# Attention in a hybrid encoder: two heads' scores, probabilities and outputs handled as one unit

## The chip, the cores and the metric

The kernel runs on one core of one Trainium2 chip. The metric is the device time of one execution in microseconds (us); times are medians of the runs shown. A core has a matrix engine (TensorE, PE in the profile, with its weight loads as PEld), a vector engine (VectorE, DVE), an activation engine (ScalarE, ACT), a general engine (GpSimd, POOL) and a queue engine that issues transfers (SyncE, SP). Each runs its own list of instructions in order, and they wait for each other through semaphores. TensorE writes its results into eight banks of PSUM, each of 128 partitions by 512 float32 numbers; VectorE and ScalarE read them.

## The reference, cut to what matters

Two layers of an encoder. Each normalises its rows, multiplies them by a wide weight matrix, computes four kinds of attention side by side, gates and merges them, and ends in a mixture of 16 experts. All is float32. The attention of one head for one tile of 128 queries is:

```python
s = jnp.einsum('bqhgd,bkhd->bhgqk', qblk, k, preferred_element_type=jnp.float32) * scale
p = jax.nn.softmax(s, axis=-1).astype(v.dtype)
return jnp.einsum('bhgqk,bkhd->bqhgd', p, v)
```

There are 768 tokens in two sequences: one of 256 (2 tiles of 128) and one of 512 (4 tiles). A sequence attends to itself. The branches are A (8 heads of 64, 2 key heads), B (8 heads of 96 = 64 + 32, values of 64), C (8 heads of 64, a window of the neighbouring tiles, a distance penalty and a sink), and X (4 heads of 64 over a memory of 256 keys). A and B score a query tile against 256 keys in the short sequence and 512 in the long one; C against 256 keys, or 384 in the two middle tiles of the long sequence; X against 256 always.

## The kernel before

Each engine's program is written out by hand, with semaphore waits; nothing is scheduled by a tool. A layer goes: rows and projections; branch A in two passes (`attend` for it = 0 and 1, four heads each); B in four passes of two heads, with the projection of the next pair and one column block of the C/X projection between them; C in two passes of four heads; X in one pass of four heads; then gates, output projection, routing, experts. So `attend` runs 9 times a layer and 18 times in all.

Inside `attend` the work is a list of units, `br.units`. A unit is one head and one query tile: 24 units in a pass of A, C or X and 12 in one of B, 168 a layer. Heads come in pairs; in a pair the order is short sequence head 0 (2 tiles), head 1 (2 tiles), long sequence head 0 (4 tiles), head 1 (4 tiles). A unit goes through seven steps on four engines:

- PE L1471 `scores(u)`: one matmul of the queries (64 rows of the array, 96 in B) with the window of keys into score bank u % 4. The profile shows a float32 matmul as two.
- DVE L1159 `maxima(u)`: the negated row maximum, read from the bank. In C, L1152 first adds the penalty and writes the result to `PR`, L1155 takes the maximum there, L1157 joins it with the sink.
- ACT L803 `exps(u)`: the exponential into `PR[:, u % 3]`, with the row sum (and in C the sink's exponential, L797).
- DVE L1190: the reciprocal of the row sum (in C after L1188 adds the sink).
- POOL L639 `norm_p`: the probabilities times the reciprocal, in place.
- PE L1479 `turn(u)`: transposes of the 128x128 blocks of `PR`, one for each key tile, into bank 3 or 4.
- ACT L817: the copy of that bank into `PT`, the stationary layout for the last product.

After the last tile of a head and sequence, PE L1504 (L1499 in C) `output(u)` multiplies the values with `PT`: key tile by key tile, 64 output rows for a head, head 0 in rows 0 to 63 of bank 5 or 6 and head 1 in rows 64 to 127. DVE L1177 `outputs` copies the finished pair out.

What sets the order is how the loops are written. PE issues `scores(u + 3)`, then `turn(u)`, then any `output` that came due a unit ago. ACT issues `exps(u + 2)` ahead of the copy of u. DVE waits for the exponential of u, takes its reciprocal, and then issues `maxima(u + 3)` (u + 2 in C):

```python
                    dve.reciprocal(prec[:, m], psums[:, m]).then_inc(p_rec.sem, 1)
                    if u + ahead < nu:
                        maxima(u + ahead)
```

## Time and profile before

| | |
|---|---|
| median of 3 runs | 4194.4 us (4192.86 to 4196.01) |
| span of the profiled execution (first to last instruction) | 4180.8 us |
| median less that span | 13.6 us |
| PE busy | 3603.7 us (86%) |
| DVE busy | 1949.1 us (47%) |
| ACT busy | 1800.1 us (43%) |
| POOL busy | 1069.5 us (26%) |
| mean granted TensorE clock | 0.912 of full speed |

The engines' times overlap, so they don't add up to the span. Only the span of the profiled execution is recorded. The granted clock is the share of its 2.4 GHz that TensorE was given; in a stretch at 0.5 it ran at 1.2 GHz. The 18 passes of `attend`, from the first score of a pass to the end of its last output, take 427.5 us in the first layer and 432.5 us in the second, 860 us in all or 21% of the span.

### The profile page before, as it was taken

The numbers are of one execution on the slowest core, as the hardware profiler recorded it, in microseconds if no ns is written. First come the engines' busy times: TensorE is split into PE (matmuls) and PEld (weight loads), VectorE is DVE, ScalarE is ACT, GpSimd is POOL, SyncE is SP. The second block draws the span as 40 slices with busy tenths as digits, with TensorE's granted clock in tenths as the row PEclk, the third lists the DMA queues.
The fourth block names the chain that finished last, engine by engine and source line by source line (L and its number), as shares of the span: only waits on it lengthen the run. The fifth ranks groups of instructions, "written<-read, shape, count | busy, mean of one in ns | idle before, by whom it ended". The sixth has DMA issues, their size and how long they took to land.

```text
span 4180.8 us, 54944 instructions
## 1 busy us (share of the span) xinstructions
PE 3603.7 (86%) x19108; PEld 2737.9 (65%) x19108; DVE 1949.1 (47%) x2474; ACT 1800.1 (43%) x2780; POOL 1069.5 (26%) x604
## 2 busy tenths in 40 slices
PE   5999878899999688888869998788999987888886
PEld 4835645599998455556567375456999975556554
DVE  3423346222222777776734333452222237777775
ACT  3344445311112566666533444443111135666664
POOL 0021112100000556566500201111000005666664
PEclk9988988799999799999989899788999988999998
DMA  4101000211114689989641011002111227899896
GB/s 170 43 12 34 25 18 12 87 59 58 54 45 156 213 300 305 319 304 309 235 145 33 12 39 33 4 16 94 55 51 58 97 99 256 294 318 315 303 312 219
DMA packets 317901, 575.80 MB, mean 138 GB/s; under 512 B 14656, under 2 KB 100672, under 8 KB 317664
## 3 DMA queue, kind: packets, MB, share of 16 engines
q1 hardware_dynamic: 310288, 544.85, 37.2%
q0 software_dynamic: 7472, 29.17, 3.3%
q8 instruction: 76, 1.25, 0.1%
q14 instruction: 65, 0.53, 0.0%
HBM read 539.37 MB, written 40.89 MB: 139 GB/s over the span
## 4 chain that ended last, share of the span: by engine, by line
PE 70%; issue 12%; DVE 8%; POOL 6%; ACT 2%; DVEq 1%; DMA 1%; SPq 1%; POOLq 0%; ACTq 0%
PE bank L1413 13%; PE bank L1415 13%; PE bank L1414 13%; PE bank L1620 7%; PE bank L1471 5%; PE bank L1504 5%; PE bank L1641 4%; POOL wlo_more L644 4%; PE bank L1479 3%; PE bank L1499 2%; DVE wlo_more L1022 1%; PE bank L1574 1%; POOL PR L639 1%; PE bank L1576 1%; DVE YS L1400 1%
## 5 line engine op out<-in xcount | busy, mean ns | idle before, releaser
L1413 PE MATMUL bank<-whi,hT_hi 128*128 128x256 f32 (+1 forms) x2624 | 780.4, 297 | 12.3 <-DVE hT_lo L1034 6.8
L1415 PE MATMUL bank<-whi,hT_lo 128*128 128x256 f32 (+1 forms) x2624 | 743.1, 283 | 0.0
L1414 PE MATMUL bank<-wlo,hT_hi 128*128 128x256 f32 (+1 forms) x2624 | 742.9, 283 | 0.0
L639 POOL TENSOR_SCALAR PR<-PR,prec 128x256 f32<-128x256 f32 (+2 forms) x336 | 190.8, 569 | 1380.6 <-DVE prec L1190 1380.5
L1022 DVE TENSOR_TENSOR wlo<-mraw,whi 128x2048 fp32r<-128x2048 f32 x128 | 457.6, 3576 | 132.1 <-ACT whi L718 132.1
L1413 PEld LDWEIGHTS bank<-whi,hT_hi 128*128 128x128 f32 x2624 | 504.0, 192 | 20.9 <-issue 15.9
L1414 PEld LDWEIGHTS bank<-wlo,hT_hi 128*128 128x128 f32 x2624 | 504.3, 192 | 5.0
L1415 PEld LDWEIGHTS bank<-whi,hT_lo 128*128 128x128 f32 x2624 | 503.7, 192 | 0.0
L1022 DVE TENSOR_TENSOR wlo_more<-mraw,whi_more 128x2048 fp32r<-128x2048 f32 x128 | 421.2, 3290 | 99.7 <-ACT whi_more L718 99.5
L718 ACT ACTIVATE whi_more<-mraw 128x2048 fp32r<-128x2048 f32 x192 | 367.4, 1914 | 226.6 <-PE bank L1415 226.2
L718 ACT ACTIVATE whi<-mraw 128x2048 fp32r<-128x2048 f32 x192 | 366.9, 1912 | 47.2 <-PE bank L1415 47.2
L644 POOL TENSOR_TENSOR wlo<-mraw,whi 128x2048 fp32r<-128x2048 f32 x64 | 299.7, 4683 | 340.4 <-ACT whi L718 340.3
L655 POOL COPY ig<-idxT 96x1 uint32 (+1 forms) x32 | 81.6, 2549 | 1167.4 <-DVEq L1358 1167.4
L942 ACT ACTIVATE sgb<-bank 128x256 f32<-128x256 f32 x192 | 73.6, 383 | 691.2 <-PE bank L1620 691.2
L1471 PE MATMUL bank<-KT,QT 64*128 64x256 f32 (+4 forms) x672 | 333.3, 613 | 17.0 <-ACT KT L768 17.0
L1413 PE MATMUL bank<-whi_more,xsT_hi 128*96 128x512 f32 x512 | 230.0, 449 | 135.8 <-POOL wlo_more L644 135.8
L1620 PE MATMUL bank<-wdir,oT 128*128 128x256 f32 x1344 | 321.7, 379 | 0.0
L644 POOL TENSOR_TENSOR wlo_more<-mraw,whi_more 128x2048 fp32r<-128x2048 f32 x64 | 312.9, 4896 | 11.7 <-ACT whi_more L718 11.1
L1479 PEld LDWEIGHTS bank<-ident,PR 128*128 128x128 f32 x960 | 115.4, 158 | 303.3 <-POOL PR L639 205.4
L1159 DVE TENSOR_REDUCE nmax<-bank 128x1 f32<-128x512 f32 (+1 forms) x240 | 135.3, 566 | 382.1 <-PE bank L1471 381.9
L817 ACT ACTIVATE PT<-bank 128x256 f32<-128x256 f32 (+2 forms) x336 | 156.3, 470 | 310.6 <-PE bank L1479 309.4
L1479 PE MATMUL bank<-ident,PR 128*128 128x128 f32 x960 | 202.6, 327 | 82.7 <-POOL PR L639 73.6
(210 smaller groups left out, 6309.3 us busy)
## 6 DMA issues: line engine op xcount, KB each, us to landing
mraw<-in_w_gate_up_dram SPq DMA_DIRECT2D x256, 1024.0 KB, 6.1
mraw<-in_w_down_dram SPq DMA_DIRECT2D x128, 1024.0 KB, 7.1
wraw<-in_w_in_dram SPq DMA_DIRECT2D x50, 1024.0 KB, 5.4
o_rows<-OS SPq DMA_DIRECT2D x24, 384.0 KB, 2.4
oT<-o_rows SPq DMA_DIRECT2D x2, 4608.0 KB, 15.5
wdir<-in_w_branch_dram SPq DMA_DIRECT2D x8, 1024.0 KB, 7.8
wdir<-in_w_out_dram SPq DMA_DIRECT2D x8, 1024.0 KB, 5.3
xin<-x_acc SPq DMA_DIRECT2D x2, 3072.0 KB, 21.0
```

Of the source, the lines that this page charges most:

```text
L639: pool.tensor_scalar(PR[:, u % 3, 0:n], PR[:, u % 3, 0:n], prec[:, u % 4:u % 4 + 1], 1.0, ALU.mult, ALU.mult).then_inc(p_norm.sem, 1)
L644: pool.tensor_tensor(m_lo(pos), mraw[:, pos % MSLOTS, :], m_hi(pos), ALU.subtract)\
L718: act.activation(m_hi(pos), mraw[:, pos % MSLOTS, :], ACT.Copy).then_inc(hi_made.sem, 1)
L1022: dve.tensor_tensor(m_lo(pos), mraw[:, pos % MSLOTS, :], m_hi(pos), ALU.subtract)\
L1413: pe.matmul(out, lhs_hi, rhs_hi, start=first, stop=False)
L1414: pe.matmul(out, lhs_hi, rhs_lo, start=False, stop=False)
L1415: return pe.matmul(out, lhs_lo, rhs_hi, start=False, stop=last)
L1471: pe.matmul(score_banks[u % 4][:, 0:br.window(u)[1] * P], br.q(QT, h, t), br.k(KT, u), start=True, stop=True)\
L1479: ins = pe.transpose(bank[3 + u % 2][:, k * P:(k + 1) * P], PR[:, u % 3, k * P:(k + 1) * P], ident[:])
L1504: ins = pe.matmul(bank[5 + s][r:r + HD, 0:nq], v_of(br, h, s, k, it), PT[:, br.hs(u) % 2, k, 0:nq], start=k == 0, stop=k == nk - 1)
L1620: ins = pe.matmul(bank[2 + g % 2][:, 0:CW], oT[:, 4 * b + k, t * P:(t + 1) * P], wdir[:, b // 2, kk * CW:(kk + 1) * CW], start=k == 0, sto ...
L1641: ins = pe.matmul(bank[g % 4][:, 0:CW], mT[:, k, t * P:(t + 1) * P], wdir[:, c % 2, k * CW:(k + 1) * CW], start=k == 0, stop=k == KD - 1)
```

## The change

The unit is now a pair of heads at one query tile: 12 units in a pass of A, C or X and 6 in one of B, 84 a layer. In each unit every step is done for both heads i = 0 and 1 before the semaphore is raised once:

- `scores(u)` writes head 0 to bank 0 or 2 and head 1 to bank 1 or 3, side by side. The eight banks are now one tensor, so one `tensor_reduce` reads two.
- One maximum and one reciprocal serve both heads (two columns). In C the penalty is still added by two instructions; maximum, sink and sum are one each.
- Exponentials, normalisations, transposes and copies are two of each, one after the other. `PR` has two slots of two heads where it had three of one. The transposes go to bank 4 (head 0) and bank 7 (head 1).
- `output(u)` alternates between the heads for each key tile, so that consecutive matmuls write rows 0 to 63 and rows 64 to 127.
- The look-ahead: PE issues `scores(u + 1)`, then `output(u - 1)` if due, then `turn(u)`. DVE issues `maxima(u + 1)`, then waits for the exponentials of u and takes their reciprocal. ACT issues `exps(u + 1)` ahead of the copies of u.

The diff, cut to its core; semaphore counts, sizes of small tiles and the offsets of the arena are left out:

```diff
@@ -79,9 +79,8 @@
         self.units = []
         for pair in range(heads // 2):
             for s, (t0, n) in enumerate(SEQS):
-                for h in (2 * pair, 2 * pair + 1):
-                    for t in range(t0, t0 + n):
-                        self.units.append((h, s, t, t == t0 + n - 1))
+                for t in range(t0, t0 + n):
+                    self.units.append((2 * pair, s, t, t == t0 + n - 1))
...
-        PR = take("PR", [P, 3, 512])
+        PR = take("PR", [P, 2, 2, 512])
         PT = take("PT", [P, 2, 4, 512])
...
-        bank = [ctx.enter_context(nc.psum_tensor(f"bank{i}", [P, 512], F32)) for i in range(8)]
+        banks = ctx.enter_context(nc.psum_tensor("bank", [P, 8, 512], F32))
+        bank = [banks[:, i, :] for i in range(8)]
...
-        score_banks = [bank[i] for i in (0, 1, 2, 7)]
+        turn_banks = [bank[i] for i in (4, 7)]
...
                     n = br.window(u)[1] * P
-                    pool.tensor_scalar(PR[:, u % 3, 0:n], PR[:, u % 3, 0:n], prec[:, u % 4:u % 4 + 1], 1.0,
-                                       ALU.mult, ALU.mult).then_inc(p_norm.sem, 1)
+                    for i in range(2):
+                        m = u % 4 * 2 + i
+                        ins = pool.tensor_scalar(PR[:, u % 2, i, 0:n], PR[:, u % 2, i, 0:n], prec[:, m:m + 1], 1.0,
+                                                 ALU.mult, ALU.mult)
+                    ins.then_inc(p_norm.sem, 1)
...
                     act.wait_ge(sc_max.sem, sc_max.at(l, u0 + u))
-                    if br.name == "C":
-                        src = PR[:, u % 3, 0:n]
-                        act.activation(esink[:, u % 4:u % 4 + 1], it_sink[:, h:h + 1], ACT.Exp,
-                                       bias=nmax[:, u % 4:u % 4 + 1])
-                    else:
-                        act.wait_ge(p_turn.sem, p_turn.at(l, u0 + u - 3))
-                        src = score_banks[u % 4][:, 0:n]
-                    act.activation(PR[:, u % 3, 0:n], src, ACT.Exp, bias=nmax[:, u % 4:u % 4 + 1],
-                                   accum_out=psums[:, u % 4:u % 4 + 1]).then_inc(p_exp.sem, 1)
+                    if br.name != "C":
+                        act.wait_ge(p_turn.sem, p_turn.at(l, u0 + u - 2))
+                    for i in range(2):
+                        m = slice(u % 4 * 2 + i, u % 4 * 2 + i + 1)
+                        src = bank[u % 2 * 2 + i][:, 0:n]
+                        if br.name == "C":
+                            src = PR[:, u % 2, i, 0:n]
+                            act.activation(esink[:, m], it_sink[:, h + i:h + i + 1], ACT.Exp, bias=nmax[:, m])
+                        ins = act.activation(PR[:, u % 2, i, 0:n], src, ACT.Exp, bias=nmax[:, m], accum_out=psums[:, m])
+                    ins.then_inc(p_exp.sem, 1)
                 exps(0)
-                exps(1)
                 for u, (h, s, t, last) in enumerate(br.units):
-                    if u + 2 < nu:
-                        exps(u + 2)
+                    if u + 1 < nu:
+                        exps(u + 1)
                     act.wait_ge(p_turn.sem, p_turn.at(l, u0 + u))
                     t0, _ = SEQS[s]
                     if t == t0:
-                        act.wait_ge(pv_mm.sem, pv_mm.at(l, br.hs0 + it * (2 * br.heads) + br.hs(u) - 2))
+                        act.wait_ge(pv_mm.sem, pv_mm.at(l, br.hs0 + it * br.heads + br.hs(u) - 1))
                     k0, n = br.window(u)
-                    act.activation(PT[:, br.hs(u) % 2, k0:k0 + n, (t - t0) * P:(t - t0 + 1) * P],
-                                   bank[3 + u % 2][:, 0:n * P].rearrange("p (k n) -> p k n", k=n), ACT.Copy)\
-                       .then_inc(p_ev.sem, 1)
+                    for i in range(2):
+                        ins = act.activation(PT[:, i, k0:k0 + n, (t - t0) * P:(t - t0 + 1) * P],
+                                             turn_banks[i][:, 0:n * P].rearrange("p (k n) -> p k n", k=n), ACT.Copy)
+                    ins.then_inc(p_ev.sem, 1)
...
                     dve.wait_ge(sc_mm.sem, sc_mm.at(l, u0 + u))
                     if br.name == "C":
-                        dve.wait_ge(p_turn.sem, p_turn.at(l, u0 + u - 3))
+                        dve.wait_ge(p_turn.sem, p_turn.at(l, u0 + u - 2))
                         o = (3 - (t - SEQS[s][0]) + k0) * P
-                        dve.scalar_tensor_tensor(out=PR[:, u % 3, 0:n], in0=ndist[:, o:o + n], scalar=it_slope[:, h:h + 1],
-                                                 in1=score_banks[u % 4][:, 0:n], op0=ALU.mult, op1=ALU.add)
+                        for i in range(2):
+                            dve.scalar_tensor_tensor(out=PR[:, u % 2, i, 0:n], in0=ndist[:, o:o + n],
+                                                     scalar=it_slope[:, h + i:h + i + 1],
+                                                     in1=bank[u % 2 * 2 + i][:, 0:n], op0=ALU.mult, op1=ALU.add)
                         dve.drain()
-                        dve.tensor_reduce(nraw[:, m], PR[:, u % 3, 0:n], AX.X, ALU.max, negate=True)
+                        dve.tensor_reduce(nraw[:, m], PR[:, u % 2, :, 0:n], AX.X, ALU.max, negate=True)
                         dve.drain()
-                        dve.tensor_tensor(nmax[:, m], nraw[:, m], it_nsink[:, h:h + 1], ALU.min).then_inc(sc_max.sem, 1)
+                        dve.tensor_tensor(nmax[:, m], nraw[:, m], it_nsink[:, h:h + 2], ALU.min).then_inc(sc_max.sem, 1)
                     else:
-                        dve.tensor_reduce(nmax[:, m], score_banks[u % 4][:, 0:n], AX.X, ALU.max, negate=True)\
+                        dve.tensor_reduce(nmax[:, m], banks[:, u % 2 * 2:u % 2 * 2 + 2, 0:n], AX.X, ALU.max, negate=True)\
                            .then_inc(sc_max.sem, 1)
...
-                ahead = 2 if br.name == "C" else 3
-                for u in range(ahead):
-                    maxima(u)
-                due = []
+                maxima(0)
                 for u, (h, s, t, last) in enumerate(br.units):
+                    if u + 1 < nu:
+                        maxima(u + 1)
                     dve.wait_ge(p_exp.sem, p_exp.at(l, u0 + u))
-                    m = slice(u % 4, u % 4 + 1)
+                    m = slice(u % 4 * 2, u % 4 * 2 + 2)
                     if br.name == "C":
                         dve.tensor_tensor(psums[:, m], psums[:, m], esink[:, m], ALU.add)
                         dve.drain()
                     dve.reciprocal(prec[:, m], psums[:, m]).then_inc(p_rec.sem, 1)
-                    if u + ahead < nu:
-                        maxima(u + ahead)
-                    if br.name == "A" and it == 1 and 12 <= u < 12 + NT:
-                        bc_norm(l, u - 12)
-                    if last and h % 2:
-                        due.append(u)
-                    if due and u >= due[0] + 3:
-                        outputs(due.pop(0))
-                for u in due:
-                    outputs(u)
+                    if u and br.units[u - 1][3]:
+                        outputs(u - 1)
+                    if br.name == "A" and it == 1 and u >= 9:
+                        for i in range(2):
+                            bc_norm(l, 2 * (u - 9) + i)
+                outputs(nu - 1)
...
                 def scores(u):
                     h, s, t, last = br.units[u]
-                    pe.wait_ge(p_exp.sem, p_exp.at(l, u0 + u - 4))
-                    pe.matmul(score_banks[u % 4][:, 0:br.window(u)[1] * P], br.q(QT, h, t), br.k(KT, u), start=True, stop=True)\
-                      .then_inc(sc_mm.sem, 1)
+                    pe.wait_ge(p_exp.sem, p_exp.at(l, u0 + u - 2))
+                    for i in range(2):
+                        ins = pe.matmul(bank[u % 2 * 2 + i][:, 0:br.window(u)[1] * P], br.q(QT, h + i, t), br.k(KT, u, i),
+                                        start=True, stop=True)
+                    ins.then_inc(sc_mm.sem, 1)
                 def turn(u):
                     h, s, t, last = br.units[u]
                     pe.wait_ge(p_norm.sem, p_norm.at(l, u0 + u))
-                    pe.wait_ge(p_ev.sem, p_ev.at(l, u0 + u - 2))
-                    for k in range(br.window(u)[1]):
-                        ins = pe.transpose(bank[3 + u % 2][:, k * P:(k + 1) * P], PR[:, u % 3, k * P:(k + 1) * P], ident[:])
+                    pe.wait_ge(p_ev.sem, p_ev.at(l, u0 + u - 1))
+                    for i in range(2):
+                        for k in range(br.window(u)[1]):
+                            ins = pe.transpose(turn_banks[i][:, k * P:(k + 1) * P], PR[:, u % 2, i, k * P:(k + 1) * P],
+                                               ident[:])
                     ins.then_inc(p_turn.sem, 1)
...
                     for k in range(nk):
-                        ins = pe.matmul(bank[5 + s][r:r + HD, 0:nq], v_of(br, h, s, k, it), PT[:, br.hs(u) % 2, k, 0:nq],
-                                        start=k == 0, stop=k == nk - 1)
+                        for i in range(2):
+                            ins = pe.matmul(bank[5 + s][i * HD:(i + 1) * HD, 0:nq], v_of(br, h + i, s, k, it),
+                                            PT[:, i, k, 0:nq], start=k == 0, stop=k == nk - 1)
                     ins.then_inc(pv_mm.sem, 1)
-                for u in range(3):
-                    scores(u)
-                due = []
+                scores(0)
                 for u, (h, s, t, last) in enumerate(br.units):
-                    if u + 3 < nu:
-                        scores(u + 3)
+                    if u + 1 < nu:
+                        scores(u + 1)
+                    if u and br.units[u - 1][3]:
+                        output(u - 1)
                     turn(u)
-                    for v in due:
-                        output(v)
-                    due = [u] if last else []
-                for v in due:
-                    output(v)
+                output(nu - 1)
```

PE's order in a pass of branch B, where the last output of the short sequence is issued. `KT,QT` are scores, `ident,PR` the transposes, `PT,VS` the output. Before:

```order
L1471 MATMUL bank<-KT,QT 128x512 [waits p_exp]
L1476 ISA
L1479 MATMUL bank<-ident,PR 128x128 [waits p_ev,p_norm]
L1479 MATMUL bank<-ident,PR 128x128 x3
L1504 MATMUL bank<-PT,VS 64x256 [waits p_ev]
L1504 MATMUL bank<-PT,VS 64x256
L1471 MATMUL bank<-KT,QT 128x512 [waits p_exp]
```

After, at the same place:

```order
L1470 MATMUL bank<-KT,QT 128x512 [waits p_exp]
L1470 MATMUL bank<-KT,QT 128x512
L1490 ISA [waits p_ev]
L1506 MATMUL bank<-PT,VS 64x256 [waits o_ev]
L1506 MATMUL bank<-PT,VS 64x256 x3
L1476 ISA
L1480 MATMUL bank<-ident,PR 128x128 [waits p_ev,p_norm]
L1480 MATMUL bank<-ident,PR 128x128 x7
```

The output stood behind the next unit's transposes and ahead of a score; it stands now behind a score and ahead of the transposes. A score is two matmuls, and a unit of the long sequence has eight transposes where it had four.

DVE's order at the start of a pass of B: `nmax` is the maximum, `prec` the reciprocal. Before, with the numbers of the banks:

```order
L1159 TENSOR_REDUCE nmax<-bank0 128x1 [waits sc_mm]
L1147 ISA
L1159 TENSOR_REDUCE nmax<-bank1 128x1 [waits sc_mm]
L1147 ISA
L1159 TENSOR_REDUCE nmax<-bank2 128x1 [waits sc_mm]
L1190 RECIPROCAL prec<-psums 128x1 [waits p_exp]
L1147 ISA
L1159 TENSOR_REDUCE nmax<-bank7 128x1 [waits sc_mm]
L1190 RECIPROCAL prec<-psums 128x1 [waits p_exp]
```

After (`bank` is the one tensor that holds all eight):

```order
L1166 TENSOR_REDUCE nmax<-bank 128x2 [waits sc_mm]
L1152 ISA
L1166 TENSOR_REDUCE nmax<-bank 128x2 [waits sc_mm]
L1192 RECIPROCAL prec<-psums 128x2 [waits p_exp]
L1152 ISA
```

Three maxima, each of one head, stood ahead of the first reciprocal; now two stand there, each of two heads. From then on one maximum and one reciprocal alternate in both.

## Rows read from the trace of the kernel before

**Rows 1.** The page: the chain's lines, and the copies to PT.

```profile
PE bank L1413 13%; PE bank L1415 13%; PE bank L1414 13%; PE bank L1620 7%; PE bank L1471 5%; PE bank L1504 5%; PE bank L1641 4%; POOL wlo_more L644 4%; PE bank L1479 3%; PE bank L1499 2%; DVE wlo_more L1022 1%; PE bank L1574 1%; POOL PR L639 1%; PE bank L1576 1%; DVE YS L1400 1%
...
L817 ACT ACTIVATE PT<-bank 128x256 f32<-128x256 f32 (+2 forms) x336 | 156.3, 470 | 310.6 <-PE bank L1479 309.4
```

**Rows 2.** Stretches of A, B, C, X, layer sums; after busy times clock, DMA.

```profile
196.25:266.85 70.60, 65.67 (x176) 25.41 (x176) 17.43 (x51) 28.41 (x73) 14.85 (x24) 0.78 0.02 6
...
443.40:472.87 29.47, 24.54 (x89) 11.10 (x89) 8.57 (x25) 16.89 (x38) 7.42 (x12) 1.00 0.00 1
...
680.22:738.67 58.45, 51.07 (x216) 31.26 (x216) 34.87 (x123) 27.93 (x96) 12.32 (x24) 0.77 0.02 8
756.09:807.95 51.86, 47.97 (x128) 19.88 (x128) 13.00 (x51) 23.52 (x75) 11.41 (x24) 0.70 0.37 132
sum 427.54, PE 380.56 PEld 177.79 DVE 157.52 ACT 209.30 POOL 95.40; mean PE 42.28 PEld 19.75 DVE 17.50 ACT 23.26 POOL 10.60
...
sum 432.52, PE 385.64 PEld 180.49 DVE 157.45 ACT 209.76 POOL 95.40; mean PE 42.85 PEld 20.05 DVE 17.49 ACT 23.31 POOL 10.60
```

**Rows 3.** Timeline, pass of B, 512 keys: start, length, instruction, [idle before].

```profile
586.20 0.69 POOL L639 TENSOR_SCALAR PR<-PR,prec 128x512 f32<-128x512 f32 x1 [0.94 <-DVE prec L1190]
...
586.87 0.69 DVE L1159 TENSOR_REDUCE nmax<-bank 128x1 f32<-128x512 f32 x1 [0.87 <-PE bank L1471]
...
586.95 0.66 PE L1479 MATMUL bank<-ident,PR 128*128 128x128 f32 x4
...
587.44 1.02 PE L1471 MATMUL bank<-KT,QT 96*128 96x512 f32 x2
587.48 0.15 DVE L1190 RECIPROCAL prec<-psums 128x1 f32<-128x1 f32 x1
...
588.50 0.69 DVE L1159 TENSOR_REDUCE nmax<-bank 128x1 f32<-128x512 f32 x1 [0.87 <-PE bank L1471]
```

**Rows 4.** Timeline of the pass of X, 256 keys.

```profile
782.14 0.42 DVE L1159 TENSOR_REDUCE nmax<-bank 128x1 f32<-128x256 f32 x1 [3.85 <-PE bank L1471]
...
782.48 0.15 DVE L1190 RECIPROCAL prec<-psums 128x1 f32<-128x1 f32 x1
...
782.83 0.48 POOL L639 TENSOR_SCALAR PR<-PR,prec 128x256 f32<-128x256 f32 x1 [3.86 <-DVE prec L1190]
...
783.36 0.44 PE L1479 MATMUL bank<-ident,PR 128*128 128x128 f32 x2 [0.27 <-POOL PR L639]
...
783.73 0.70 PE L1471 MATMUL bank<-KT,QT 64*128 64x256 f32 x2
...
784.47 0.42 DVE L1159 TENSOR_REDUCE nmax<-bank 128x1 f32<-128x256 f32 x1 [0.84 <-PE bank L1471]
```

**Rows 5.** Timeline of DVE in a pass of C, 256 keys.

```profile
637.30 0.48 DVE L1152 SCALAR_TENSOR_TENSOR PR<-ndist,it_slope,bank 128x256 f32<-128x256 f32 x1
...
638.65 0.16 DVE L1190 RECIPROCAL prec<-psums 128x1 f32<-128x1 f32 x1
638.82 0.48 DVE L1152 SCALAR_TENSOR_TENSOR PR<-ndist,it_slope,bank 128x256 f32<-128x256 f32 x1
```

**Rows 6.** Timeline of PE, pass of C: scores, heads 0, 0, 1, 1.

```profile
680.22 1.14 PE L1471 MATMUL bank<-KT,QT 64*128 64x256 f32 x8 [0.93 <-ACT KT L768]
```

**Rows 7.** Timeline of PE at the start of a pass of B.

```profile
568.58 1.99 PE L1471 MATMUL bank<-KT,QT 96*128 96x256 f32 x8 [1.08 <-ACT KT L768]
572.67 0.69 PE L1479 MATMUL bank<-ident,PR 128*128 128x128 f32 x2 [2.10 <-POOL PR L639]
573.15 1.91 PE L1471 MATMUL bank<-KT,QT 96*128 96x512 f32 x2
```

**Rows 8.** Timeline of PE, a pass of A: one head's output, 512 keys.

```profile
293.22 3.65 PE L1504 MATMUL bank<-PT,Z 128*64 128x512 f32 x8
```

**Rows 9.** Timeline of PE, pass of A, clock at 0.5.

```profile
224.71 2.07 PE L1471 MATMUL bank<-KT,QT 64*128 64x512 f32 x2
226.71 1.11 PE L1479 MATMUL bank<-ident,PR 128*128 128x128 f32 x4
```

More of the change, by code:

```diff
@@ L112, in q, with k @@
         return QT[(h % 2) * HD:(h % 2 + 1) * HD, h // 2, c]
-    def k(self, KT, u):
+    def k(self, KT, u, i):
         h, s, t, last = self.units[u]
+        h += i
         k0, nk = self.window(u)
@@ L124 @@
     "A": Branch("A", 2, 4, HD, 0, 0, 0, 0, 6),
-    "B": Branch("B", 4, 2, BQK, 48, 16, 4, 22, 8),
-    "C": Branch("C", 2, 4, HD, 96, 32, 8, 54, 6),
-    "X": Branch("X", 1, 4, HD, 144, 48, 12, 66, 6),
+    "B": Branch("B", 4, 2, BQK, 24, 8, 4, 22, 8),
+    "C": Branch("C", 2, 4, HD, 48, 16, 8, 54, 6),
+    "X": Branch("X", 1, 4, HD, 72, 24, 12, 66, 6),
 }
@@ L173, in build @@
         row_rt = sb("row_rt", [P, MT + NT])
-        nmax = sb("nmax", [P, 4])
-        nraw = sb("nraw", [P, 4])
-        psums = sb("psums", [P, 4])
-        esink = sb("esink", [P, 4])
-        prec = sb("prec", [P, 4])
+        nmax = sb("nmax", [P, 8])
+        nraw = sb("nraw", [P, 8])
+        psums = sb("psums", [P, 8])
+        esink = sb("esink", [P, 8])
+        prec = sb("prec", [P, 8])
         it_slope = sb("it_slope", [P, 4])
@@ L213, in build @@
         rows_region = region("rows_region", 2 * KD * NTOK * 4)
-        arena = region("arena", 93952)
+        arena = region("arena", 96000)
         small = region("small", 4352)
@@ L284, in build @@
         mraw = take("mraw", [P, MSLOTS, SLOT])
-        take("before_whi_more", [P, (93952 // 4) - (MSLOTS + 2 * (WSLOTS - 2)) * SLOT])
+        take("before_whi_more", [P, (96000 // 4) - (MSLOTS + 2 * (WSLOTS - 2)) * SLOT])
         whi_more = take("whi_more", [P, WSLOTS - 2, SLOT], F32R)
@@ L342, in build @@
         bp_ev = sig("bp_ev", 24)
-        sc_mm = sig("sc_mm", 168)
-        sc_max = sig("sc_max", 168)
-        p_exp = sig("p_exp", 168)
-        p_rec = sig("p_rec", 168)
-        p_norm = sig("p_norm", 168)
-        p_turn = sig("p_turn", 168)
-        p_ev = sig("p_ev", 168)
-        pv_mm = sig("pv_mm", 56)
+        sc_mm = sig("sc_mm", 84)
+        sc_max = sig("sc_max", 84)
+        p_exp = sig("p_exp", 84)
+        p_rec = sig("p_rec", 84)
+        p_norm = sig("p_norm", 84)
+        p_turn = sig("p_turn", 84)
+        p_ev = sig("p_ev", 84)
+        pv_mm = sig("pv_mm", 28)
         o_ev = sig("o_ev", 28)
@@ L1165, in outputs @@
                     n = it * (br.heads // 2) + (br.pair0 + h // 2)
+                    dve.wait_ge(pv_mm.sem, pv_mm.at(l, br.hs0 + it * br.heads + br.hs(u)))
+                    t0, nt = SEQS[s]
                     if br.name == "X":
-                        dve.wait_ge(pv_mm.sem, pv_mm.at(l, br.hs0 + br.hs(u)))
-                        t0, nt = SEQS[s]
                         dve.tensor_copy(oT[:, 12 + h // 2, t0 * P:(t0 + nt) * P], bank[5 + s][:, 0:nt * P])\
@@ L1486, in output @@
                     n = it * (br.heads // 2) + (br.pair0 + h // 2)
-                    if h % 2 == 0:
-                        pe.wait_ge(o_ev.sem, o_ev.at(l, 2 * n + s - 2))
+                    pe.wait_ge(o_ev.sem, o_ev.at(l, 2 * n + s - 2))
                     nq = SEQS[s][1] * P
-                    r = h % 2 * HD
                     nk = br.nkt(s)
                     if br.name == "C":
-                        for i in range(SEQS[s][1]):
-                            k0, n = br.window(u - (SEQS[s][1] - 1) + i)
-                            c = slice(i * P, (i + 1) * P)
+                        for q in range(SEQS[s][1]):
+                            k0, n = br.window(u - (SEQS[s][1] - 1) + q)
+                            c = slice(q * P, (q + 1) * P)
                             for k in range(k0, k0 + n):
-                                ins = pe.matmul(bank[5 + s][r:r + HD, c], v_of(br, h, s, k, it),
-                                                PT[:, br.hs(u) % 2, k, c], start=k == k0, stop=k == k0 + n - 1)
+                                for i in range(2):
+                                    ins = pe.matmul(bank[5 + s][i * HD:(i + 1) * HD, c], v_of(br, h + i, s, k, it),
+                                                    PT[:, i, k, c], start=k == k0, stop=k == k0 + n - 1)
                         ins.then_inc(pv_mm.sem, 1)
```

5 lines of the change are left out of this document (2 added, 3 removed).

## The prediction

> **What bounds the kernel now.** I read the page first. Most of the chain that ended last is the projections and the experts, which the change doesn't touch; of its lines, L1471, L1504, L1479, L1499 and L639 (5, 5, 3, 2 and 1%) are in `attend` [rows 1]. Then the stretches: the 18 passes take 427.5 + 432.5 = 860 us, and everything else is left alone. The granted clock differs from pass to pass: 0.78 in a pass of A, 1.00 in the best of B, 0.77 in C, 0.70 in X [rows 2].
>
> Then the timeline of a pass of B with 512 keys, at full clock. PE looks busy, but the order of DVE ties its steps into a loop. A reciprocal stands behind a maximum, that maximum waits for a score, the score stands behind transposes on PE, and these wait for the normalisation that an earlier reciprocal released. The hops: reciprocal to normalisation 0.35 us [rows 4]; normalisation to transposes 0.75 (586.20 to 586.95); four transposes to the next score 0.49; score to maximum 1.06 (587.44 to 588.50); maximum to the next reciprocal 0.61 (586.87 to 587.48) [rows 3]. The sum is 3.26 us. The maxima come 1.63 us apart, which is half: with three units of look-ahead the loop spans two units. For 256 keys the hops are 0.35, 0.53, 0.37, 0.74, 0.34, in sum 2.33 us for two units [rows 4]. In C, DVE itself is full: penalty to penalty is 1.52 us with no idle time [rows 5], 3.04 us for two units. In a cold stretch of A a unit costs PE more than the loop: 2.0 us of score [rows 9] and about 1.05 of transposes.
>
> **The change, part by part.** With one pair of look-ahead the loop still exists: `maxima(u + 1)` stands ahead of the reciprocal of u and needs `scores(u + 1)`, which PE issues behind `turn(u - 1)`, which needs the reciprocal of u - 1. It now spans one unit of two heads, so two heads again take one turn of the loop, but a turn has the work of both heads in it:
>
> - Normalisation: a second POOL instruction, +0.69 (0.48 for 256 keys) [rows 3, 4]: 1.44 and 1.01.
> - Transposes: eight for 512 keys, four for 256. At full clock one takes 0.11 (0.66 busy for four, 0.44 for two) [rows 3, 4]: 0.93 and 0.49.
> - Scores: the two heads' queries lie in rows 0 to 63 and 64 to 127. The trace shows what such neighbours do: four units of heads 0, 0, 1, 1 end in 1.14 us in C, four of B, with 96 rows, take 1.99 [rows 6, 7]. I take it that two halves run together: 1.06 and 0.74 as before. In B the second score comes after the first: 1.06 + 0.90 = 1.96.
> - Maximum: one instruction over two banks. From 0.42 for 256 and 0.69 for 512 elements [rows 3, 4] each 256 more cost 0.27: 1.15 and 0.61 to the reciprocal. Bounds: 0.61 if width were free, 1.30 as two instructions.
> - The second head's reciprocal is saved, but only one stood in a turn of the loop, so that gives nothing.
>
> The loop for two heads, at full clock: A 0.35 + 1.44 + 0.93 + 1.06 + 1.15 = 4.93 us against 3.26; 256 keys 3.20 against 2.33; B 5.83 against 3.26. In C the path from penalty to reciprocal was 1.35 [rows 5] and gets a second penalty (0.48) and a wider maximum (0.27): 0.35 + 1.01 + 0.49 + 0.74 + 2.10 = 4.69 against 3.04; with 384 keys I estimate 5.8; two thirds to one third, 5.05.
>
> ACT is hidden: in the pass of A it is busy 28.4 us for 24 units [rows 2], 2.4 us for two, with a loop of 3.2 to 4.9.
>
> Outputs: one head's 512-key output takes 3.65 us [rows 8], and in the old order it stood in the loop. Now it stands between a score and transposes, where PE waits for maximum, reciprocal and normalisation: 1.15 + 0.35 + 1.44 = 2.9 us of cover. Alternating halves of the output rows are not in the trace. Bounds: 3.65 us for a pair if they overlap, 7.3 if not; the nearest row is the overlap of the score halves [rows 6], so I take 3.65. In A the long output falls among 256-key units and shows about 2.4 us; short outputs are hidden.
>
> One pass at full clock. Head: the first transposes came 4.1 us after the first score [rows 7]; one more exponential and normalisation make 5.2 (5.6 in B and C). Last loop 2.35 (C 3.0, X 1.6), since no score follows. Tail: transposes, two copies (each near the 0.47 mean [rows 1] plus hops) and the output, 6.0 (C 5.4, X 3.8). Between them ten loops (four in B):
> A: transposes 4 x 0.49 + 6 x 0.93, scores 2 x 0.74 + 8 x 1.06, maxima 2 x 0.61 + 8 x 1.15, normalisations 3 x 1.01 + 7 x 1.44, 10 x 0.35 = 44.5. With head, last loop, tail and the 2.4: 60.5.
> B: 2.84 + 4 x 1.96 + 4 x 1.15 + (1.01 + 3 x 1.44) + 1.4 = 22.0; in all 36.0, against 29.5 for the undisturbed pass [rows 2].
> C: 10 x 5.05 + 5.6 + 3.0 + 5.4 = 64.5. X: 10 x 3.20 + 10.6 = 42.6.
> Sum of 4 A, 8 B, 4 C, 2 X: 242 + 288 + 258 + 85 = 873 us, 13 more than now.
>
> At 1.2 GHz a 512-key score costs 1.05 us more and four transposes 0.5 more [rows 3, 9], and a pair's long output 3.6. Over a whole pass: A +27 (transposes 8, scores 9.5, two outputs 7, ends 2.5), B +17.4 (3, 8.4, 3.6, ends 2.4), C +15.6, X +14. All 18 passes at half clock: 1211 us.
>
> **The clock.** This decides most. In before the clock fell where PE stood idle between short pieces of work: at the start of the pass of B it waited 2.10 us for POOL, and the next 512-key score took 1.91 us instead of 1.02 [rows 3, 7]. The clock is full where the passes of B run densely, and is 0.70 in X and 0.77 in C, where each wait of PE weighs more [rows 2]. After the change PE waits 2.9 us in every loop of 4.9. So I expect falls all along the passes, with recoveries in dense stretches: 0.70 in A and B, as X now, and 0.60 in C and X. Then A is 60.5 + 0.6 x 27 = 76.7, B 46.4, C 64.5 + 0.8 x 15.6 = 77.0, X 53.8; in all 307 + 371 + 308 + 108 = 1094, against 860: +234. The sum stands against the median, 4194.4, as the 13.6 us outside the span are unchanged: **4428 us**.
>
> The Trainium skill, "TensorE: Matmul & The Clock Gate", section "A second HAM failure mode: psum-queue depth-cycling", speaks against the change: "the PE micro-idles between MM groups frequently enough that HAM oscillates". By that rule the time would be the 4428; with the clock levels that the passes have now, it would be 4312. The wait of 2.10 us with its slow score agrees with the rule.
>
> The same skill, "TensorEngine Tiling (Array Packing)", section "Key Properties", says that different tiles can load and multiply in parallel, for columns as for rows. By that the pair's output costs 3.65; no trace here shows it for columns. The time if it fails is below.
>
> **Rivals.**
> - The clock stays where each branch has it now (about 0.79, 0.95, 0.78, 0.70). For it: dense halves of the array. Against: PE's waits grow from under 1 us to 2.9 [rows 3]. A 72, B 37.7, C 71.4, X 51: 978 us, 4312.
> - Output halves don't overlap. A's two long outputs show 3.65 us more each at full clock, twice that at half, B's one, C's and X's about half: 46 + 46 + 25 + 13 = 130 on top, 4558.
> - The other side: overlapped halves keep the clock at 2.4 GHz throughout (L1470, L1506). All passes at full clock are 873 us, 4207. It decides above a mean clock of 0.97, and the result is faster if my loops are also 2% too long; at 5% too long it gives 4165. Against it: the gaps.
> - The loop isn't what holds the passes, and PE's saved work (half the scores in A, C, X, half the outputs) moves nothing: 4190 to 4200.
>
> **How the numbers follow.** Forecast 0.55; clock as now 0.2; no overlap of outputs 0.15; full clock 0.07, half of it faster; nothing moves 0.03. The range goes from under the second case to the edge of the third and to all passes at half clock (4545): 4290 to 4545. A measurement of this kernel tells 0.2% (8 us) from no change. Faster 0.04, same 0.04, slower 0.92.
>
> **What would show it.** The timeline of B at full clock with maxima 5.8 us apart; POOL twice in a row, then eight transposes; in A two scores' matmuls starting together; PE's idle time before L1480 put down to POOL, near 3 us a unit; the granted clock of the passes of B below 0.8. Wrong if DVE's order isn't the loop (maxima closer than 4.5 us in A), if the clock holds, or if outputs take 7 us.

## The result, and the profile after

The changed kernel takes 4407.5 us (median of 4 runs, 4403.8 to 4408.0) against 4193.6 us of the kernel before in the same comparison: a ratio of 1.0509, interval 1.0494 to 1.0524. It is slower, as forecast (4428), and inside the range.

The page of the kernel after: the chain of work that ended last, its shares by line, and three groups of instructions (columns: busy us and mean ns of one, then idle time before them and what ended it):

```profile
PE bank L1411 12%; PE bank L1413 12%; PE bank L1412 12%; PE bank L1618 7%; PE bank L1470 6%; PE bank L1480 5%; PE bank L1639 4%; POOL wlo_more L648 3%; PE bank L1506 2%; POOL PR L642 2%; DVE wlo_more L1027 1%; PE bank L1572 1%; PE bank L1574 1%; DVE YS L1398 1%; PE bank L1684 1%
...
L642 POOL TENSOR_SCALAR PR<-PR,prec 128x256 f32<-128x256 f32 (+2 forms) x336 | 189.8, 577 | 1603.2 <-DVE prec L1192 1603.2
L1480 PE MATMUL bank<-ident,PR 128*128 128x128 f32 x960 | 226.5, 400 | 407.1 <-POOL PR L642 386.8
...
L1166 DVE TENSOR_REDUCE nmax<-bank 128x2 f32<-128x1024 f32 (+1 forms) x120 | 116.7, 976 | 478.8 <-PE bank L1470 478.8
```

PE waits 387 us for the normalisation on POOL ahead of the transposes, and the maxima wait 479 us for the scores: two edges of the same loop. The outputs (L1506) are 2% of the chain, where L1504 had 5% in [rows 1].

The first pass of A, of B and of C, and X, after (columns as in [rows 2]):

```profile
core 0: us, PE busy (x) PEld busy (x) DVE busy (x) ACT busy (x) POOL busy (x), PEclk, DMA share, GB/s
193.07:270.38 77.31, 48.54 (x176) 23.56 (x176) 15.05 (x27) 28.14 (x73) 14.61 (x24) 0.67 0.01 5
...
390.20:435.23 45.03, 29.29 (x89) 14.83 (x89) 7.33 (x13) 16.45 (x38) 7.29 (x12) 0.70 0.00 1
...
693.95:769.93 75.98, 38.61 (x216) 25.77 (x216) 27.24 (x75) 28.36 (x97) 12.03 (x24) 0.58 0.02 6
...
866.47:919.55 53.08, 34.91 (x128) 16.30 (x128) 10.88 (x27) 24.47 (x75) 11.17 (x24) 0.60 0.36 129
```

In the pass of A PE did its work in 48.5 us where it had 65.7 in [rows 2], at a lower clock, and still the pass is 6.7 us longer. No engine is full; all wait for each other.

One 512-key unit of B after, from its timeline:

```profile
652.00 1.97 PE L1480 MATMUL bank<-ident,PR 128*128 128x128 f32 x8 [2.95 <-POOL PR L642]
...
653.76 2.52 PE L1470 MATMUL bank<-KT,QT 96*128 96x512 f32 x4
...
656.32 1.23 DVE L1166 TENSOR_REDUCE nmax<-bank 128x2 f32<-128x1024 f32 x1 [5.93 <-PE bank L1470]
657.46 0.15 DVE L1192 RECIPROCAL prec<-psums 128x2 f32<-128x2 f32 x1
...
657.82 1.36 POOL L642 TENSOR_SCALAR PR<-PR,prec 128x512 f32<-128x512 f32 x2 [5.87 <-DVE prec L1192]
...
659.23 1.97 PE L1480 MATMUL bank<-ident,PR 128*128 128x128 f32 x8 [2.95 <-POOL PR L642]
```

From transposes to transposes it is 7.23 us for two heads, each hop behind the other; in [rows 3] two heads took 3.26. Eight transposes take 1.97 us, behind 2.95 us in which PE stood idle; at full clock they take 1.09 (filler run, below).

Over all 18 passes (each from its first score to the end of its last output) the sum is 1086.1 us against 860.0, +226.1; the rest of the span is 3320.2 against 3320.8 us. That rest lies between 3318 and 3329 us in the trace of every kernel below, so the passes carry the differences.

### The profile page after: what moved, and what is told of

Its sections match the earlier page's. It is cut to its first block, busy times and chain, and to the rows that moved or that the text cites. A ratio compares the mean times of both kernels' runs of the same rounds, so it can differ in the third digit from the quotient of the medians.

```text
span 4406.3 us, 53112 instructions
## 1 busy us (share of the span) xinstructions
PE 3496.9 (79%) x19108; PEld 2730.8 (62%) x19108; DVE 1902.9 (43%) x2042; ACT 1792.9 (41%) x2780; POOL 1066.6 (24%) x604
## 4 chain that ended last, share of the span: by engine, by line
PE 66%; issue 14%; DVE 8%; POOL 6%; ACT 2%; DVEq 1%; DMA 1%; SPq 1%; POOLq 0%; ACTq 0%
PE bank L1411 12%; PE bank L1413 12%; PE bank L1412 12%; PE bank L1618 7%; PE bank L1470 6%; PE bank L1480 5%; PE bank L1639 4%; POOL wlo_more L648 3%; PE bank L1506 2%; POOL PR L642 2%; DVE wlo_more L1027 1%; PE bank L1572 1%; PE bank L1574 1%; DVE YS L1398 1%; PE bank L1684 1%
## 5 line engine op out<-in xcount | busy, mean ns | idle before, releaser
L1480 PE MATMUL bank<-ident,PR 128*128 128x128 f32 x960 | 226.5, 400 | 407.1 <-POOL PR L642 386.8
L1480 PEld LDWEIGHTS bank<-ident,PR 128*128 128x128 f32 x960 | 165.8, 204 | 533.9 <-POOL PR L642 505.0
L1166 DVE TENSOR_REDUCE nmax<-bank 128x2 f32<-128x1024 f32 (+1 forms) x120 | 116.7, 976 | 478.8 <-PE bank L1470 478.8
L1470 PE MATMUL bank<-KT,QT 64*128 64x256 f32 (+4 forms) x672 | 268.8, 739 | 17.2 <-ACT KT L772 17.2
L1618 PEld LDWEIGHTS bank<-wdir,oT 128*128 128x128 f32 x1344 | 241.3, 190 | 25.7
```

The lines of the kernel that those rows point to most:

```text
L1166: dve.tensor_reduce(nmax[:, m], banks[:, u % 2 * 2:u % 2 * 2 + 2, 0:n], AX.X, ALU.max, negate=True)\
L1470: ins = pe.matmul(bank[u % 2 * 2 + i][:, 0:br.window(u)[1] * P], br.q(QT, h + i, t), br.k(KT, u, i), start=True, stop=True)
L1480: ins = pe.transpose(turn_banks[i][:, k * P:(k + 1) * P], PR[:, u % 2, i, k * P:(k + 1) * P], ident[:])
L1618: ins = pe.matmul(bank[2 + g % 2][:, 0:CW], oT[:, 4 * b + k, t * P:(t + 1) * P], wdir[:, b // 2, kk * CW:(kk + 1) * CW], start=k == 0, sto ...
```

## The experiments

Lengths of passes are means over all passes of A, B, C and X, in that order, in us; windows in the fences are the first pass of each.

**Filler for the clock.** Transposes that nobody reads, in PE's wait for the normalisation:

```diff
-                    pe.wait_ge(p_norm.sem, p_norm.at(l, u0 + u))
                     pe.wait_ge(p_ev.sem, p_ev.at(l, u0 + u - 1))
+                    for k in range(28 if u == 0 else 16 if br.window(u)[1] == 4 else 10):
+                        pe.transpose(turn_banks[0][:, 0:P], ident[:], ident[:])
+                    pe.wait_ge(p_norm.sem, p_norm.at(l, u0 + u))
```

> The changed kernel with filler on TensorE: while it waits for the normalisation of a unit it transposes the identity matrix into the first of the banks that the real transposes then overwrite, 16 times for 512 keys, 10 times for fewer, 28 times at the start of a pass. The loop stays as it is; only PE's idle time shrinks. Theory of the clock: the passes run at full clock (granted over 0.95 in them), with the lengths of the forecast's sum at full clock, 60.5, 36.0, 64.5 and 42.6 us, 873 us in all instead of 1086: time 4195 to 4230. If the filler does not hold the clock up, it delays the loop where it does not fit into the wait (28 x 0.21 us and 16 x 0.21 us at half clock) and the time is over 4450. If the clock does not matter to the loop: 4408.

4289.0 us (4274.6 to 4296.5), 59 above the expected span. Passes 64.9, 38.5, 71.7, 45.6 us, granted clock 0.99, 0.97, 0.79, 0.98. Two causes showed: in the last unit and behind an output the wait is short, and the filler itself was late there; in C ten were too few to hold the clock. The second form has a quarter of the filler in those units and 22 in C:

> The changed kernel with extra transposes of the identity into a turn bank in TensorE's wait for the weights: 28 in the first unit of a pass, then 16 (512 keys), 10 (256 keys) and 22 in C, but a quarter of that in the last unit and in the unit after an output, where the filler of the earlier run lay on the path. They compute nothing that is used. Theory (a loop of hops, made longer where the clock falls): all passes at a granted clock of 0.93 or more, and their lengths come to the sums made for full clock, A 60 to 63, B 36 to 38, C 64 to 67, X 42 to 45 us, 880 to 915 us together, so a run of 4190 to 4235 us, near the time of before though every hop is still there. Rival (the clock is only a symptom, the filler costs what it gives back): passes at 946 us or more as in the earlier run, 4280 us or more.

4218.8 us (4214.2 to 4221.7), ratio 1.0081 [1.0057, 1.0104]. Its first passes of A, B, C and X, then rows of its timeline, the first from A, the others from B:

```profile
195.25:257.43 62.18, 48.34 (x318) 30.71 (x318) 14.84 (x27) 28.17 (x73) 14.62 (x24) 1.00 0.02 7
363.81:400.01 36.20, 27.89 (x167) 18.69 (x167) 7.23 (x13) 16.47 (x38) 7.30 (x12) 1.00 0.00 1
629.37:693.48 64.11, 48.06 (x418) 37.52 (x418) 27.21 (x75) 28.38 (x97) 12.03 (x24) 1.00 0.02 8
778.74:822.67 43.93, 36.26 (x234) 22.43 (x234) 10.78 (x27) 24.49 (x75) 11.19 (x24) 0.96 0.44 156
```

```profile
290.70 3.65 PE L1511 MATMUL bank<-PT,Z 128*64 128x512 f32 x16 [0.62 <-ACT PT L822]
...
451.19 1.91 PE L1481 MATMUL bank<-ident 128*128 128x128 f32 x16
451.39 1.22 DVE L1166 TENSOR_REDUCE nmax<-bank 128x2 f32<-128x1024 f32 x1 [4.13 <-PE bank L1470]
...
454.30 1.09 PE L1485 MATMUL bank<-ident,PR 128*128 128x128 f32 x8 [1.20 <-POOL PR L642]
...
457.15 1.23 DVE L1166 TENSOR_REDUCE nmax<-bank 128x2 f32<-128x1024 f32 x1 [4.46 <-PE bank L1470]
```

The loop is untouched and PE does more, yet the passes fall from 1086.1 to 888.1 us. The maxima are 5.76 us apart; the forecast for full clock was 5.83. So 198 us is what full clock gives back with the loop closed. That doesn't leave only 28 of the 226 us to the loop, since the kernel before didn't run at full clock either (0.78, 0.94, 0.78, 0.70). An estimate, on a straight line between the changed kernel's passes and the filler's: at those clocks the closed loop would take about 970 us, so some 110 us are the loop at equal clock and some 110 the clock that fell with it.

**The reciprocal back ahead of the next maximum**, as in the kernel before:

```diff
-                    if u + 1 < nu:
-                        maxima(u + 1)
                     dve.wait_ge(p_exp.sem, p_exp.at(l, u0 + u))
...
                     dve.reciprocal(prec[:, m], psums[:, m]).then_inc(p_rec.sem, 1)
+                    if u + 1 < nu:
+                        maxima(u + 1)
```

> The changed kernel with one thing moved on VectorE: the reciprocals of unit u are issued ahead of the maximum of unit u + 1. Theory L (the loop through VectorE's order, one pair long, holds the passes): the loop opens. The next one runs from transposes of u - 1 over score, maximum, two exponentials (1.45 us), reciprocal and two normalisations to the transposes of u + 1, so it spans two units: for 512 keys in A 0.93 + 1.06 + 1.26 + 1.5 + 0.35 + 1.44 = 6.5, 3.3 us a pair instead of 4.9, for 256 keys 2.2 instead of 3.2, for C about 3.4 instead of 5.05. PE then waits less and the clock in the passes rises above the 0.60 to 0.70 they have now. Time 4150 to 4220. Rival W (the doubled work of each step, and not the order, makes the passes long): within 20 us of 4408. Rival K (the lost clock is what costs): the order alone changes little, over 4350.

4121.8 us (4119.8 to 4130.3), ratio 0.9857 [0.9824, 0.9891]: 28 below the expected span, and 1.4% faster than before. Passes 53.1, 34.0, 59.7, 39.2, 801.9 together, with a clock of 0.87, 0.80, 0.66, 0.75 and no filler. In B:

```profile
558.75 1.23 DVE L1166 TENSOR_REDUCE nmax<-bank 128x2 f32<-128x1024 f32 x1 [1.56 <-PE bank L1470]
561.50 0.17 DVE L1190 RECIPROCAL prec<-psums 128x2 f32<-128x2 f32 x1 [1.51 <-ACT PR L808]
561.66 1.23 DVE L1166 TENSOR_REDUCE nmax<-bank 128x2 f32<-128x1024 f32 x1
```

The maxima are 2.91 us apart, half of 5.76: the same hops now span two units. The wait fell with the loop, and the clock rose by itself: the falls of the clock in the changed kernel are a consequence of the closed loop, and the filler's 198 us and these 284 aren't to be added.

**The same order imposed on the kernel before**, with its three units of look-ahead, and beside it that kernel with two units and its own order:

```diff
@@ first: order @@
                 for u, (h, s, t, last) in enumerate(br.units):
+                    if u + ahead < nu:
+                        maxima(u + ahead)
                     dve.wait_ge(p_exp.sem, p_exp.at(l, u0 + u))
...
-                    if u + ahead < nu:
-                        maxima(u + ahead)
@@ second: look-ahead @@
-                ahead = 2 if br.name == "C" else 3
+                ahead = 1 if br.name == "C" else 2
...
-                    if u + 3 < nu:
-                        scores(u + 3)
+                    if u + 2 < nu:
+                        scores(u + 2)
```

> The kernel before, look-ahead untouched (three units, two in C), with the next unit's maximum issued ahead of the reciprocal instead of behind it: the order that the changed kernel has. Theory (the maximum in front of the reciprocal closes the round after one unit): the period for 512 keys goes from 1.63 to about 3.3 us, and the passes, with 16 of 24 units so in A, become 89, 45, 82 and 74 us at full clock, 1190 us together, up to 1370 where the clock falls to half: 4510 to 4700 us, worse than the changed kernel though no head is paired. Rival (three units of look-ahead hide the order of two VectorE instructions): within 30 us of before.

> The kernel before with scores and maxima run two units ahead instead of three (C: maxima one instead of two), reciprocal still ahead of the next maximum. Theory (what counts is how many units lie between a score and the turn that has to end before the next score: in the order of before a maximum holds up only the next unit's reciprocal, so the round still spans two units): the steady period for 512 keys stays at 1.6 to 1.7 us, only ends of passes and C lose, 4180 to 4240 us. Rival (every unit of look-ahead counts, so that losing one of three costs a third): the period becomes about 2.4 us, passes some 250 us longer, 4400 us or more.

The order alone: 4762.5 us (4759.8 to 4767.4), ratio 1.1381 [1.1355, 1.1407], 62 above the expected span; passes 119.5, 55.4, 85.1, 86.0, 1434 together, with a clock of 0.56 to 0.62. The look-ahead alone: 4301.0 us, ratio 1.0287 [1.0255, 1.0319], passes 69.8, 34.3, 79.3, 51.6. In B, DVE of the first kernel, and then DVE and PE of the second:

```profile
508.24 0.69 DVE L1159 TENSOR_REDUCE nmax<-bank 128x1 f32<-128x512 f32 x1 [3.81 <-PE bank L1471]
508.85 0.15 DVE L1192 RECIPROCAL prec<-psums 128x1 f32<-128x1 f32 x1
...
512.80 0.69 DVE L1159 TENSOR_REDUCE nmax<-bank 128x1 f32<-128x512 f32 x1 [3.49 <-PE bank L1471]
```

```profile
530.98 0.69 DVE L1159 TENSOR_REDUCE nmax<-bank 128x1 f32<-128x512 f32 x1 [0.87 <-PE bank L1471]
...
532.61 0.69 DVE L1159 TENSOR_REDUCE nmax<-bank 128x1 f32<-128x512 f32 x1 [0.87 <-PE bank L1471]
...
533.27 3.65 PE L1504 MATMUL bank<-PT,VS 128*64 128x512 f32 x8
536.85 1.12 PE L1471 MATMUL bank<-KT,QT 96*128 96x512 f32 x2
```

With two units of look-ahead the period stays 1.63 us, as in [rows 3]. That figure is the shortest steady one, from one place in a pass; but the intervals before it (3.39, 1.30 and 1.96 us in both kernels) are the same too. With three units and the maximum first it is 4.56, all of it at a clock of 0.50; less the 1.55 us that a score and four transposes cost more there, the estimate for full clock is 3.0, near double. So the order is the larger part.

The total of the second was a miss by 61 us, and so look-ahead isn't free. C, with only one unit ahead, went from 57.6 to 79.3 us a pass, which I had put down as small. B loses 3.8 us a pass, and the rows show where: the last score (536.85) now stands behind a head's output of 3.65 us, which in the kernel before had no score behind it.

**One multiplication fewer in the hop.** The second head's weights are normalised on DVE, behind the reciprocal:

```diff
-                    for i in range(2):
-                        ins = pool.tensor_scalar(PR[:, u % 2, i, 0:n], ...
+                    ins = pool.tensor_scalar(PR[:, u % 2, 0, 0:n], ...
...
+                    dve.tensor_scalar(PR[:, u % 2, 1, 0:n], PR[:, u % 2, 1, 0:n], prec[:, ...],
+                                      None, ALU.mult).then_inc(p_norm2.sem, 1)
```

> The changed kernel with the second head's weights multiplied on VectorE, right behind the reciprocal, while GpSimd multiplies the first head's. Theory (one loop through scores, maximum, reciprocal, weights and turn, a unit per round): the hop on GpSimd is one multiplication instead of two, so each unit is shorter by 0.6 to 0.7 us for 512 keys and about 0.4 us for 256 (less where VectorE's own multiplication ends later than GpSimd's): 168 units by some 0.5 us, 60 to 110 us in the run, 4300 to 4350 us. Rival (TensorE or ScalarE is the bound in the pass, or VectorE becomes it): the time stays within 15 us of the changed kernel's 4407.

4326.9 us (4325.6 to 4330.5), 80.6 below the changed kernel and inside the expected span; passes 69.9, 42.5, 71.5, 46.9. No engine was near full, and one hop less (0.69 us for 512 keys) gave 80.6 us over 168 units, 0.48 a unit: a loop, not a busy engine.

**Outputs head by head** (both branches of `output`, all key tiles of head 0 and then of head 1):

```diff
-                    for k in range(nk):
-                        for i in range(2):
+                    for i in range(2):
+                        for k in range(nk):
```

> The changed kernel with the outputs issued head by head again: all key tiles of head 0, then all of head 1, instead of alternating. Theory O (alternation is what lets the two halves of the output rows run together): long outputs take 7.2 us at full clock where they take 4 to 5 now, and the time rises by 60 to 130 us, to 4470 to 4540. Rival: the matrix engine overlaps the halves whatever the order, or the outputs hide in the wait anyway: within 10 us of 4408.

4443.4 us (4436.1 to 4444.4), +35.9, less than expected. Two long outputs in A, the first at full clock:

```profile
311.01 5.42 PE L1506 MATMUL bank<-PT,Z 128*64 128x512 f32 x16
...
345.30 6.98 PE L1506 MATMUL bank<-PT,Z 128*64 128x512 f32 x16 [1.25 <-ACT PT L822]
```

At full clock it takes 5.42 us, against 3.65 of the alternating order (filler run, above). The records of single matmuls show why: in all sixteen long outputs of A and B four of the eight pairs still start within 0.08 us of each other, and the other eight matmuls start one by one, where the alternating order has eight pairs. So issuing head by head takes half of the overlap away in these, and none in X, where a head has four matmuls and all pairs stay. An estimate: 16 x 1.77 = 28 us, of the 35.9 found. The price of no overlap at all wasn't measured.

**Opening the loop further.** Two pairs of look-ahead (the four score banks allow it), reciprocal first:

```diff
+                scores(1)
...
-                    if u + 1 < nu:
-                        scores(u + 1)
+                    if u + 2 < nu:
+                        scores(u + 2)
```

> The changed kernel with reciprocals ahead of maxima and, in A, B and X, scores and maxima two pairs ahead instead of one (the four score banks allow it); C keeps one pair of look-ahead. Theory L: the loop through VectorE spans two units, 4.93 / 2 = 2.5 us a pair for 512 keys, so the next limit is the probabilities' two slots: transposes, two copies, two exponentials, reciprocal, two normalisations, 0.93 + 0.25 + 1.08 + 1.45 + 0.1 + 0.35 + 1.44 = 5.6 for two units, 2.8 us a pair; for 256 keys 1.9. With outputs overlapped A comes to 42 to 50 us, B to 25 to 29, X to 30 to 38, C as with the reciprocal first. Time 4040 to 4130, faster than the kernel before. If the doubled steps and not the look-ahead hold the passes: no better than with the reciprocal first alone.

4069.6 us, ratio 0.9728 [0.9693, 0.9762], inside the expected span, with B just above its own (25 to 29); passes 49.9, 30.8, 58.7, 34.9. From it three steps: the second head's copy to `PT` on DVE; or, in C, `PR` as three slots of 384 keys and two units ahead; or both, with the normalisation split between GpSimd and VectorE.

> The kernel with two pairs of look-ahead and the reciprocal first, and the second head's copy out of the turn bank moved from ScalarE to VectorE (behind the reciprocal of the next unit). There ScalarE is busy for about 2.6 of 3.0 us of a 512-key unit. Theory (the round scores, maximum, next unit's reciprocal, weights, turn still spans two units and is about 5.5 us: 2.8 us a unit): ScalarE is no bound, the time stays within 25 us of the 4070 of that kernel, 4045 to 4095. Rival (ScalarE is the bound of the unit): a unit loses the copy's 0.5 us, 4000 to 4040 us.

> The kernel with two pairs of look-ahead, and in C, which there still ran one unit ahead because the maxima write the weights' slot and there were two, three slots of 384 keys and also two units ahead. Theory (in C the round reciprocal, next maximum, next exponentials, next reciprocal spans one unit, some 4.9 us; with two units ahead it spans two): C falls from 58.7 us to 38 to 46 us a pass, four passes, 4000 to 4035 us. Rival (VectorE and ScalarE, each busy about 28 of the 59 us, or the clock at 0.6 bound C): C stays above 52 us, 4045 us or more.

> All that shortens the round or opens it, on the pair form: reciprocal first, two pairs of look-ahead (C too, with three slots), the second head's multiplication and copy on VectorE. If the round through the multiplication is what is left, each 512-key unit loses another 0.35 us and the 256-key ones 0.2 us against the kernel with three slots: 3930 to 4010 us. If VectorE, with about 2.6 us of work for a 512-key unit, takes over as the bound: 4000 to 4050 us.

The first took 4057.9 us (ratio 0.9680 [0.9648, 0.9713]): ACT wasn't the bound. The second took 4025.9 us (0.9619 [0.9589, 0.9648]): C falls to 45.9 us, as expected. The third took 4005.3 us (0.9560 [0.9531, 0.9588]), which lies in both of its two spans and so decides nothing between them; A, B and X gained, C rose to 51.3. Hence the last, with C as in the second:

> As the run with all edits, but in C the second head's multiplication and copy stay on GpSimd and ScalarE, as in the run with three slots, since C became longer with them on VectorE (51.3 against 45.9 us a pass), which there has the slopes to add as well. If C's VectorE work was what cost it: C back at 45 to 47 us, four passes, so about 20 us less than the 4005 us of the run with all edits: 3975 to 3997 us. If C's length there was set by the clock or the order of waits instead: C stays above 49 us and the time within 10 us of 4005.

**3990.0 us** (3985.2 to 3994.2), ratio 0.9532 [0.9515, 0.9549]: the best version, 4.7% faster than before and 9.5% faster than the changed kernel, with the same pairs, and C back at 47.0 us. Its first passes of A, B, C and X:

```profile
195.76:240.58 44.82, 35.66 (x176) 17.19 (x176) 26.57 (x51) 22.26 (x61) 9.79 (x12) 0.85 0.03 10
332.22:359.16 26.94, 20.46 (x89) 11.02 (x89) 13.17 (x25) 13.64 (x32) 4.94 (x6) 0.94 0.00 1
566.80:611.93 45.13, 30.70 (x216) 20.20 (x216) 27.23 (x75) 27.49 (x97) 12.09 (x24) 0.77 0.03 10
679.12:710.45 31.33, 25.12 (x128) 12.47 (x128) 19.14 (x51) 20.11 (x63) 7.11 (x12) 0.83 0.61 219
```

## Why the prediction was right, and where its sizes were off

- *The loop.* Right. The order of DVE, one unit ahead, makes the loop span one unit of two heads. The filler run, near full clock, gives the forecast sizes: B's period 5.76 us (forecast 5.83), first passes of A 62.2 (60.5), B 36.2 (36.0), C 64.1 (64.5), X 43.9 at 0.96 (42.6), all 18 together 888.1 us (873). The two order swaps show it from both sides: undone in the changed kernel, -285.7 us; put into the kernel before, with no head paired, +575. Two readings of the kernel before were too smooth. The 1.63 us a head is one interval: the eight for 512 keys in that pass of B run from 1.08 to 3.39 us, 2.06 in the mean, since outputs and a low clock lengthen them. That "DVE itself is full" in C holds for the rows shown, not for the pass, where it is busy 34.9 of 58.5 us [rows 2]. The sum rests on neither.
- *The clock.* Right in direction and size. Forecast 0.70, 0.70, 0.60, 0.60; found 0.66, 0.69, 0.59, 0.60. That the levels came so close is partly luck: the 0.70 was X's level in the kernel before, carried over, and the 0.60 a choice. The pass lengths: A 77.0 (76.7), B 46.1 (46.4), C 75.7 (77.0), X 53.1 (53.8); +226 us against +234. Two small errors cancelled: at full clock the sum was 15 us short of the filler run, and half clock costs about 22, 16, 14 and 13 us a pass, on a straight line between the changed kernel and the filler run, where the forecast had 27, 17.4, 15.6 and 14. The filler run separates the clock from the loop: same waits, PE kept busy in them, clock 0.99 (X 0.96), passes 198 us shorter. The Trainium skill's "TensorE: Matmul & The Clock Gate", section "A second HAM failure mode: psum-queue depth-cycling", says of another kernel that short idle gaps between groups of matmuls made the clock oscillate. These traces agree: 0.865 over the span of the changed kernel and 0.946 with the gaps filled.
- *The base of the sum.* Here a term was wrong. I called the 13.6 us between the shown span and the median time "outside the span" and carried them over. The changed kernel's profiled execution took 4408.0 us with a span of 4406.3: 1.7 us lie outside. For the kernel before, the later executions with both figures on record have 2.2 to 2.4 us outside. So the other 11 to 12 were a profiled execution of before that was shorter than the median. From its span the sum is 4180.8 + 234 + 1.7 = 4416.5. Of the miss of 20.5 us, 12 are this and 8 the passes.
- *The outputs.* The two halves of the output rows run together: 16 matmuls of 512 columns in 3.65 us, what 8 take in [rows 8]. "TensorEngine Tiling (Array Packing)", section "Key Properties", in the Trainium skill says that different tiles can load and multiply in parallel, and the trace agrees for these two. The rival without overlap is refuted here; its price of 130 us stays untested.
- *The scores.* Also as assumed: in the filler run at full clock a pair's scores for 512 keys take 1.13 us in A, where each head has 64 rows, and 1.88 in B, where it has 96.
- *The rivals.* The clock as it was (4312): refuted by the clock read in the passes. Full clock (4207): it came about only with the filler, at 4218.8, where it is slower by 0.8% still. Nothing moves: refuted, since PE's work fell by 17 us in a pass of A and the pass grew.

## What to carry to other kernels

Count how many units the longest round of waits spans, not how many units the kernel looks ahead: an instruction that waits for later work, put in front of one that earlier work waits for, closes the round, here even with three units of look-ahead. Two lines of VectorE's order were worth 286 us. Pairs with the round open and two of them ahead are 2.7% faster than the single heads (4069.6 us); the way from there to 4.7% is by steps that weren't tried on the single heads. Price a wait of TensorE twice: its length, and the slower clock that the matmuls behind it run at.

## What the runs showed of the hardware that was not expected

- Useless transposes in TensorE's waits made the kernel 189 us faster (4407.5 to 4218.8), the granted clock in the passes of A going from 0.66 to 0.99.
- Matmuls of the two halves of the output rows overlap in part even where the program issues all of one head's ahead of the other's: with eight matmuls a head four pairs started together, with four a head all did.
- Work put on an engine that is busy 60% of the time can still lengthen a pass: in C, VectorE, busy 27.2 of 45.6 us, took over the second head's multiplication and copy, was then busy 35.7 of 51.7, and the passes went from 45.9 to 51.3 us, back to 47.0 without them. The granted clock fell from 0.75 to 0.60 in the same pass, and how much of the 5.4 us is the clock wasn't separated.
